# Issuing the first loads of an eight-core kernel ahead of the branch on the core's number

### What does this kernel compute?

```python
h = rmsnorm(x, norm_mix[l])                      # D_MODEL = 2048
proj = h @ w_in                                  # width 11280
qa, ka, va, gdown, ga, qb, kb, vb, gb, mg = jnp.split(proj, offs, axis=-1)
...
o_a, sa = chunked_linear_attention(q, k, v, glog, s_gla, True)      # 4 GLA heads
o_b, sb = chunked_linear_attention(qr, kr, vr, gr, s_ret, False)    # 4 retention heads
...
gates = jax.nn.sigmoid(mg).reshape(B, L, 2, D_MODEL)
m = gates[:, :, 0] * y_a + gates[:, :, 1] * y_b
x = x + m @ w_out
x = x + swiglu(rmsnorm(x, norm_ffn[l]), w_ffn_gate[l], w_ffn_up[l], w_ffn_down[l])
return rmsnorm(x, norm_final)                    # and the new states
```

### What does the change do?

The buffers of the constants, the first two x tiles and the ring get fixed addresses that both roles share (a pad of `room(...)` brings the x buffers of the two roles to the same place). The loads of the constants and of x tiles 0 and 1 are issued by SyncE, and the slabs ("V", 0) and ("K", 0) by GpSimd, before the engine's branch; both roles begin with the loads that follow them. ScalarE gets one more activation of one column, a Square, before its first tile.

```diff
+    AT_X = 127696
+    RING_AT = [Hv(i * 8192, 4096) for i in range(4)]
+    CST_AT = Fv(32768, NCST)
+    X_AT = [Fv(AT_X + i * 8192, D) for i in range(2)]
...
         O_HTP = room(32 * T_OWN)
+        room(AT_X - 16 * T_OWN - place[0])
         O_OT = room(32 * T_OWN)
...
-        RING = [Hv(O_RING + i * 8192, 4096) for i in range(4)]
-        CST = Fv(O_CST, NCST)
+        assert (O_RING, O_CST, O_OT + 16 * T_OWN) == (0, 32768, AT_X)
+        RING, CST = RING_AT, CST_AT
...
-        XT = [Fv(O_OT + 16 * T_OWN, D), Fv(O_OT + 16 * T_OWN + 8192, D), Fv(O_SIL, D)]
+        XT = X_AT + [Fv(O_SIL, D)]
...
             w.wait_ge(consts_ready, 1)
+            act.activation(out=SML[:, 182:183], in_=EPSC, func=AF.Square)
...
-            for key in st.order:
+            assert [(key, st.slot[key]) for key in st.order[:2]] == [(("V", 0), 2), (("K", 0), 3)]
+            for key in st.order[2:]:
...
-            sp.dma_start(out=CST[:, 0:C_CM], in_=cst[:, 0:C_CM]).then_inc(const_in, 16)
-            for i, (t0, t1) in enumerate(TX):
+            for i, (t0, t1) in enumerate(TX[2:], 2):
...
     @block.gpsimd
     def _(pool):
+        pool.dma_start(out=RING_AT[2], in_=w_rec[REC.index(("V", 0))]).then_inc(ring_in[2], 16)
+        pool.dma_start(out=RING_AT[3], in_=w_rec[REC.index(("K", 0))]).then_inc(ring_in[3], 16)
         with pool.If((pool.partition_id() & 1) == 0):
             first[3](pool)
...
     @block.sync
     def _(sp):
+        sp.dma_start(out=CST_AT[:, 0:C_CM], in_=cst[:, 0:C_CM]).then_inc(const_in, 16)
+        for i in range(2):
+            sp.dma_start(out=X_AT[i], in_=xo[i * 128:i * 128 + 128, :]).then_inc(x_in[i], 16)
         with sp.If((sp.partition_id() & 1) == 0):
             first[4](sp)
```

### What did one profiled run look like?

One profiled execution on the slowest core, in us unless ns is written; L12 is line 12 of the kernel. 1 busy time (PEld: TensorE's weight loads), 2 busy tenths in 40 slices (PEclk: granted clock), 3 DMA queues, 4 the chain that ended last, 5 costly groups with the idle time before them and its releaser, 6 DMA issues.

```text
span 2150.3 us, 29585 instructions; the slowest of 8 cores (2115.7 to 2150.3 us)
## 1 busy us (share of the span) xinstructions
PE 2050.5 (95%) x11274; PEld 1074.9 (50%) x11274; DVE 642.1 (30%) x1169; ACT 476.5 (22%) x1001; POOL 81.8 (4%) x156
## 2 busy tenths in 40 slices
PE   2999999999999999999999999999999999999996
PEld 1656575656665644444444444444444444444455
DVE  2743444543322414211123510220112111211147
ACT  2423232343553433111111200000000000000045
POOL 0000000000000000000000000000000000000000
PEclk9999999999999999999999999999999999999998
DMA  7533323132223224444463433454335343443244
GB/s 193 204 58 68 64 35 70 21 65 45 40 43 62 40 43 91 94 103 102 94 147 59 79 79 59 82 102 74 67 66 87 73 79 62 85 89 72 53 93 157
DMA packets 34433, 171.85 MB, mean 80 GB/s; under 512 B 3296, under 2 KB 10224, under 8 KB 20336
## 3 DMA queue, kind: packets, MB, share of 16 engines
q0 software_dynamic: 21488, 132.21, 34.2%
q1 hardware_dynamic: 12800, 37.67, 5.0%
HBM read 292.11 MB, written 9.96 MB: 140 GB/s over the span
## 4 chain that ended last, share of the span: by engine, by line
PE 88%; DVE 5%; issue 3%; ACT 2%; DMA 2%; SPq 0%; DVEq 0%; ACTq 0%
PE ps L626 53%; PE ps L846 18%; PE ps L651 8%; PE ps L833 5%; DMA arena<-xo 2%; DVE arena L1174 1%; PE ps L701 1%; DVE arena L1201 1%; DVE arena L1210 0%; DVE arena L1164 0%; PE ps L752 0%; PE ps L639 0%; DVE arena L1202 0%; PE ps L719 0%; DVE arena L1367 0%
## 5 line engine op out<-in xcount | busy, mean ns | idle before, releaser
L626 PE MATMUL ps<-arena 128*128 128x512 bf16 x5568 | 1237.5, 379 | 0.0
L626 PEld LDWEIGHTS ps<-arena 128*128 128x128 bf16 x5568 | 538.6, 98 | 614.4 <-issue 2.6
L846 PE MATMUL ps<-arena 128*128 128x512 bf16 (+3 forms) x2096 | 417.8, 362 | 6.6 <-DVE arena L1447 4.7
L846 PEld LDWEIGHTS ps<-arena 128*128 128x128 bf16 x2096 | 203.4, 98 | 221.8 <-issue 12.4
L651 PE MATMUL ps<-arena 128*128 128x256 bf16 x2048 | 250.0, 274 | 0.0
L1138 ACT ACTIVATE arena<-ps 128x512 f32<-128x512 f32 x88 | 52.6, 597 | 772.2 <-PE ps L626 772.1
L1447 DVE TENSOR_TENSOR arena<-arena,ps 128x512 bf16<-128x512 f32 x88 | 60.4, 687 | 533.2 <-PE ps L626 533.2
L651 PEld LDWEIGHTS ps<-arena 128*128 128x128 bf16 x2048 | 198.0, 99 | 24.9 <-issue 0.2
L1409 DVE TENSOR_TENSOR arena<-arena,ps 128x512 f32<-128x512 f32 (+3 forms) x176 | 112.3, 638 | 255.4 <-PE ps L846 255.3
L833 PE MATMUL ps<-arena 128*128 128x512 bf16 x512 | 114.6, 379 | 0.0
L1401 DVE TENSOR_TENSOR arena<-ps,arena 128x512 f32<-128x512 f32 x64 | 44.2, 691 | 208.9 <-PE ps L833 203.8
(11 more groups left out here) (96 smaller groups left out, 923.4 us busy)
## 6 DMA issues: line engine op xcount, KB each, us to landing
arena<-w_rec POOLq DMA_DIRECT2D x28, 1024.0 KB, 9.2
arena<-w_fd POOLq DMA_DIRECT2D x32, 704.0 KB, 6.9
arena<-w_fg POOLq DMA_DIRECT2D x20, 1024.0 KB, 7.6
arena<-w_fu POOLq DMA_DIRECT2D x20, 1024.0 KB, 9.4
arena<-w_ma POOLq DMA_DIRECT2D x16, 1024.0 KB, 8.1
arena<-xo SPq DMA_DIRECT2D x8, 1024.0 KB, 14.8
arena<-xp SPq DMA_DIRECT2D x8, 1024.0 KB, 5.9
arena<-w_mu POOLq DMA_DIRECT2D x16, 512.0 KB, 8.3
```

The lines of the kernel that those rows point to most:

```text
L626: ins = pe.matmul(o, lhsT=wv[:, kt, c0:c0 + m], rhs=h[:, kt, :], start=kt == 0, stop=kt == KT - 1)
L846: ins = pe.matmul(o, lhsT=wv[:, kt, (nt % 2) * 128:(nt % 2) * 128 + 128], rhs=MT[:, kt, t0:t1], start=kt == 0, stop=kt == nk - 1)
```

### How fast was the old version?

| what | value |
|---|---|
| times of three executions | 2154.26, 2446.79, 2557.59 us (median 2446.79) |
| span of the profiled execution, slowest core (core 5) | 2150.3 us |
| spans of the even cores 0, 2, 4, 6 | 2119.4, 2120.5, 2119.1, 2115.7 us |
| spans of the odd cores 1, 3, 5, 7 | 2147.9, 2148.1, 2150.3, 2148.5 us |
| mean granted TensorE clock, die 0 and die 1 | 0.990, 0.991 |
| TensorE matmul busy on core 5 | 2050.5 us (95%) |
| VectorE, ScalarE busy on core 5 | 642.1 us (30%), 476.5 us (22%) |
| DMA, core 5 | 171.85 MB, mean 80 GB/s |

### What was predicted before the run?

TensorE, at 95% of the span, was taken as the untouched bulk, and x transfers as binding the odd cores' opening. 7.7 us earlier less 1 us gave 6.7 us off 2154.26: 2147.5 us, range 2138 to 2156.

### Faster or slower?

New time over old: 0.9971, so close to no change.

| what | before | after |
|---|---|---|
| median of 20 executions, us | 2153.44 | 2149.82 |
| lowest, us | 2151.46 | 2143.21 |
| span of the slowest core in the profiled execution, us | 2150.3 | 2144.1 |
| odd cores 1, 3, 5, 7, us | 2147.9, 2148.1, 2150.3, 2148.5 | 2143.6, 2139.2, 2142.4, 2144.1 |
| even cores 0, 2, 4, 6, us | 2119.4, 2120.5, 2119.1, 2115.7 | 2122.0, 2119.0, 2120.1, 2118.6 |

The ratio of the times is 0.9971, 95% interval 0.9957 to 0.9985: a gain of 0.29%, about 6 us, small but outside its interval.

A forecast was written before the change was run, and what follows sets the result against it.

The forecast's parts named there:

- two terms of its sum: Odd cores' opening: x issued 7.7 us earlier, less 1 us for both cores of a pair loading together.
- That the odd cores decide: Odd cores set the time, with spans of about 2148 to 2150 us against 2116 to 2120 on even ones.
- How much earlier the loads start: Odd core's opening: x issued at about 3.3 us instead of 11.04, 7.7 us earlier; slabs 7.4 us earlier.
- What is given back: Both cores of a pair load together, so transfers are somewhat slower; 1 us taken off the gain.
- That the chain hangs on the x transfers: Odd core's opening: from ScalarE's start at 22.97 us the chain hangs on x transfers, 19.48 and later 15.44 us.
- That the first two tiles keep the engines busy until the third: Third x tile, issued behind the branch at about 11 us; first two tiles and slabs fill the time until then or later.
- The table load: The table load of 1.28 us moves ahead of the first tile, hidden by the x transfers.
- the strongest counter-case: Far side's code queues behind early data, third tile comes late; some 15.4 us lost, 2162 us, slower but within 2%.

### Why was the prediction right, and where its steps were off?

The forecast of 2147.5 us, a gain of 0.3%, was right: the median came out at 2149.82 us (2153.44 before), the ratio at 0.9971 (0.9957 to 0.9985), the span of the slowest core at 2144.1 us instead of 2150.3. That the size fits so well is in part luck: two terms of its sum were off in opposite directions, and the transfers from which it read the gain, those of x, carry the smaller part of it.

A measure used here is the start of the 257th matmul, which comes near the end of the opening, as a mean of the odd cores in one profiled execution of each kernel. It is called the mark.

**The main cause.** Every engine of an odd core must jump to the far side of the branch, the one behind the `Else`, and the code there has first to be fetched, in two rounds of DMA packets at about 3.5 and 8 us. Before, an odd core's DMA engines moved next to nothing for its first 11 us (a DMA share of 0.03 in the first 12 us of core 5), and from there to about 50 us they were nearly full. The change starts the loads before the branch, at 1.6 us instead of 10.7 for the slabs (mean of the odd cores), and the mark comes at 68.7 us instead of 75.0. These 6.3 us are the whole gain of the odd cores' spans in the profiled executions (6.4 us; over all executions that can be compared it is 5.1 us). Up to the mark an odd core moves the same 15.03 MB before and after; its DMA engines stood idle for 21.6 us on that way before and for 10.1 us after. With the loads put back inside the branch and all else of the change kept, the ratio was 0.9996, no gain. With the two roles exchanged in the branch and no load moved, the odd cores' mark came at 65.3 us: it is the far side that delays.

**That the odd cores decide.** Right. Their spans were 30 us longer than those of the even ones. The even cores' mark became 3.2 us later and their spans 1.2 us longer on the mean, which stays hidden.

**How much earlier the loads start.** The prediction took 7.7 us for x and 7.4 us for the slabs, as early as an even core issued before. It was 9.3 and 9.1 us (mean of the odd cores), because in front of the branch an engine does not even have to read the core's number first (issue at 1.5 us, not 3.3).

**What is given back.** The prediction took off 1 us for both cores of a pair loading together. It was more. The fourth x tile, which waits for the second slab, was issued 5.7 us earlier (28.2 instead of 33.9 us, mean of the odd cores) with slabs issued 9.1 us earlier, so 3.4 us went to slower transfers. By the packets, the engines needed 58.6 us instead of 53.4 for the same bytes up to the mark. The even cores issued their slabs 1.7 us earlier than before and their fourth tile 3.4 us later. The mis-sized terms, about 1.6 us too little won and 2.4 us too little lost, nearly cancel.

That the other core of the pair is the cause is an inference, not tested alone. With the roles exchanged, where the even core issued its slabs only at 11.0 us, the odd core's second slab was under way for 23.6 us and not for 25.9, and the same engines needed 54.4 us up to the mark, nearly as little as before. The Trainium skill, page "HBM Reference", section "Specifications (TRN2)", says that the two cores of a domain share its bandwidth. The direction of these figures agrees with it; whether that bandwidth was the limit here no run shows.

**That the chain hangs on the x transfers.** This step was the weakest. It read one core's chain; on two of the four odd cores the chain went through the slabs. With only x and the constants early, the mark came at 73.3 us, 1.7 us better than before. With only the slabs early it came at 70.2, 4.8 us better, although the first x tile was taken up later than before (25.05 us on core 5 instead of 24.27). In that kernel the odd cores' spans were 2142.9 us, no longer than with the whole change (2143.8), so that the early x is not shown to add anything; these are only two executions. Neither tile nor slab is "the" path: with x early and the wait of the fourth tile for the slab taken away the mark stayed at 73.3 us, and the second slab landed 5.4 us later. What counts in these runs is how long the DMA engines stand idle before the mark, and how much longer the same bytes take when they do not.

**That the first two tiles keep the engines busy until the third.** Wrong. The prediction had the third tile issued at about 11 us; it was issued at 16.58 us on core 5 (11.98 before), and ScalarE waited 6.46 us for it. Two things delay it. SyncE reaches its branch only at 8.3 to 10.1 us instead of 2.5 to 2.6 (odd cores), because its two reads of the core's number, which now follow its own loads, take 5.7 to 7.5 us together instead of 1.3 to 1.5. And the code waits behind data, which was the mechanism of the strongest counter-case: on core 5, where ScalarE and VectorE reach their branch at 2.5 to 2.6 us as before, the first instruction packets started at 7.9 us, not 3.5. With only the slabs early, SyncE reached its branch at 2.4 us and its first issue behind it still came 5.0 us later than before (core 5). So the counter-case had the mechanism right and its price wrong: 15.4 us were to be lost. The late third tile was harmless. With it also issued ahead of the branch it landed 0.6 us earlier, and the mark was 68.8 us, the same as without.

**The table load.** The prediction had it hidden behind the x transfers. On the odd cores it was not: the first x tile had landed (7.9 us on core 5) when ScalarE began to load the table, at 10.46 us, since the work of VectorE that it waits for came late with the far side's code. It cost nothing that shows, as the time of the first tile does not set the opening. With the table load moved and the loads in their old place the ratio was 0.9996.

### What carries over to other kernels?

Where cores take different sides of one branch, look at the first 15 us of each core, not at the slowest one's busy shares: a stretch with an empty DMA row and two rounds of instruction packets is a start that can be moved, if the loads are the same on both sides and their buffers get common addresses. When the opening is bound by its transfers, count the bytes and the idle time of the DMA engines up to a fixed point of the work; the longest visible wait for one tile says little about what its earlier issue would bring. Do not expect all of the idle time back: here 11.5 us less of it made the mark 6.3 us earlier. Exchanging the sides won 9.7 us at the mark and lost 3.9 us behind the last matmul, where the odd role then had its jump.

### What did the hardware show that was not expected?

Reading the core's number gets slower when loads are issued ahead of it. Each engine reads it in two loads (TENSOR_LOAD in the trace). On SyncE of core 5 they took 0.86 and 0.47 us before, and 4.42 and 2.75 us after. These two in the chain before:

```profile
1.06 0.86 SPq L1625
...
1.95 0.47 SPq L1625
```

On the even cores, which need no jump, the issue of the third tile still went from 4.3 to 10.2 us (core 4), of which the two reads took 7.4 us. ScalarE and VectorE of core 5, which issue no load ahead of it, still reached the branch at 2.5 to 2.6 us; but they read at 1.1 to 2.5 us, when the transfers have hardly begun. VectorE of core 4, which issues none either, took 1.15 us instead of 0.55 for its second read, which ends at 3.2 us. That speaks for the traffic as the cause and not for the engine's own queue, without settling it. With only the slabs early, issued by GpSimd, SyncE's reads took 0.79 and 0.43 us and GpSimd's 0.83 and 1.85.
